# Constants, input norm and first projection of a two-layer trunk in one block, with the norm's scaling done by columns

## The diff under test

The blocks of the constants and of `input_norm` are gone; their work stands at the head of the first layer's `project_and_attend` block. The nine row tiles are loaded first, then the `w_ada` pieces, the first three pieces of `w_in` and the remaining constants. Each tile is normalised, turned and copied unmodulated from PSUM to where the low parts will lie (one half by VectorE, one by ScalarE). The modulation vectors are computed after the turns. Then, for each chunk of 384 tokens and each of the eight column groups, ScalarE writes the scaled and shifted high part, the same value is written in place at full precision (by VectorE for even groups, ScalarE for odd ones), and VectorE subtracts the high part in place. The matmuls of the first piece wait for each column group by itself. The ring for `w_ada` lies where the high parts will lie.

```diff
@@ -253,8 +253,8 @@
-        causal_given = ring_flat[:, 0:2 * P].rearrange("p (d t) -> p d t", d=2)
-        select_given = ring_flat[:, 2 * P:8 * P].rearrange("p (d a n) -> p d a n", d=2, a=3)
+        causal_given = gate_flat[:, 2304:2304 + 2 * P].rearrange("p (d t) -> p d t", d=2)
+        select_given = gate_flat[:, 2304 + 2 * P:2304 + 8 * P].rearrange("p (d a n) -> p d a n", d=2, a=3)
...
-        with nc.Block() as block:
-            @block.sync
-            def _(sp):
-                for k, t in (("ident", ident[:, :]), ("causal", causal_given), ("row_select", select_given),
-                             ("chunk_tables", chunk_tables[:, :]),
-                             ("bias_select", bias_select[:, :, :])):
-                    sp.dma_start(t, I[k]).then_inc(sem("constants_loaded"), 16)
-                sp.wait_ge(sem("constants_loaded"), 5 * 16)
-
...
+                def take_turned_whole(self, dve, v):
+
+                    n = self.vectors[v][1]
+                    dve.wait_ge(self.sem("turned"), self.columns.index(v) + 1)
+                    turned = self.turned_at.rearrange("p (b a r) -> p b a r", b=2, r=32)[:, :, :, 0:2]
+                    to = modT[:, 2 * (n // 3) + n % 3, :, :].rearrange("p (a b) c -> p b a c", b=2)
+                    if n % 3 == 0:
+                        a = dve.tensor_copy(to, turned)
+                    else:
+                        dve.wait_ge(self.sem("gain_loaded"), 16 * len(self.scales))
+                        g = self.gpre[:, v, :].rearrange("p (a b) -> p b a", b=2)
+                        for c in range(2):
+                            a = dve.scalar_tensor_tensor(to[:, :, :, c], turned[:, :, :, c], 1.0, g, ALU.add, ALU.mult)
+                    a.then_inc(self.sem("turned_taken"), 1)
...
-            def input_norm():
...
+                    if l == 0:
+                        w_ada_ring = plain_at("w_ada_first", 8 * D, hT_at).rearrange("p (a n) -> p a n", a=8)
+                        mods = Modulation("mix_mods", ((l, 0), (l, 1)), w_ada_ring, lambda v: ps[:, 6 + v, 0:256], ps[:, 5, 0:256], own,
+                                          place=work[:, 1024:2064])
+                        x, junk = mix, work[:, 0:1024]
+                        ssq, rstd = small[:, 0:NT], small[:, NT:2 * NT]
+
+                    def x_turned(t, r):
+                        return ps[:, t % 2 * 2 + r, 0:4 * P].rearrange("p (k n) -> p k n", k=4)
+
+                    def given(n):
+
+                        return ring[:, n, :, :] if n < 2 else rows_at_lo2[:, :].rearrange("p (k n) -> p k n", k=KD)
+
+                    def given_tile(t, r):
+                        return given(t // 3)[:, 4 * r:4 * r + 4, t % 3 * P:(t % 3 + 1) * P]
+
+                    def streams(n):
+                        return ((0, CW, 0),) if n < 2 else ((0, 2 * P, 0), (2 * P, CW, 1))
+
+                    def first_loads(sp):
+                        sp.dma_start(ident[:, :], I["ident"]).then_inc(sem("first_constants_loaded"), 16)
+                        sp.dma_start(bias_select[:, :, :], I["bias_select"]).then_inc(sem("first_constants_loaded"), 16)
+                        for t in range(NT):
+                            sp.dma_start(x[:, t, :], x_tile(t, x_given)).then_inc(sem(f"in_x_loaded{t}"), 16)
+                        for c in range(mods.ring):
+                            mods.load(sp, c)
+                        mods.load_rows(sp)
+                        for c in range(mods.ring, mods.n * KD):
+                            mods.load(sp, c)
+                        for p in range(3):
+                            load_projection(sp, l, p, sem(f"first_w_loaded{p}"))
+                        for t, k in ((causal_given, "causal"), (select_given, "row_select"), (chunk_tables[:, :], "chunk_tables")):
+                            sp.dma_start(t, I[k]).then_inc(sem("constants_loaded"), 16)
+                        sp.wait_ge(sem("in_turned"), NT)
+
+                    def first_tensor(pe):
+                        pe.wait_ge(sem("first_constants_loaded"), 32)
+                        for t in range(NT):
+                            pe.wait_ge(sem("in_normed"), t + 1)
+                            if t >= 2:
+                                pe.wait_ge(sem("in_copied_dve"), t - 1)
+                                pe.wait_ge(sem("in_copied_act"), t - 1)
+                            for k in range(KD):
+                                mm = pe.transpose(x_turned(t, k // 4)[:, k % 4, :], x[:, t, k * P:(k + 1) * P], ident[:, :])
+                            mm.then_inc(sem("in_turned"), 1)
+                        pe.wait_ge(sem("cond_ready"), 1)
+                        for v in range(2):
+                            for k in range(KD):
+                                mods.multiply_piece(pe, v * KD + k)
+                                if v == 1 and k == 3:
+                                    mods.turn_row(pe, 0)
+                            mods.add_bias(pe, v)
+                        mods.turn_row(pe, 1)
+
+                    def first_scalar(act):
+                        act.dma_start(condT[:, :, :], I["condT"]).then_inc(sem("cond_loaded"), 16)
+                        act.wait_ge(sem("cond_loaded"), 16)
+                        act.activation(cond_e[:, :, :], condT[:, :, 0:2], ACT.Exp, scale=-1.0).then_inc(sem("cond_exp"), 1)
+                        act.wait_ge(sem("small_cleared"), 1)
+                        for t in range(NT + 2):
+                            if t < NT:
+                                act.wait_ge(sem(f"in_x_loaded{t}"), 16)
+                                act_step(act.activation(junk, x[:, t, :], ACT.Square, accum_out=ssq[:, t:t + 1]))
+                                act.sem_inc(sem("in_squared"), 1)
+                            if t >= 2:
+                                act.wait_ge(sem("in_turned"), t - 1)
+                                act.copy(given_tile(t - 2, 1), x_turned(t - 2, 1)).then_inc(sem("in_copied_act"), 1)
+                        mods.take_row(act, 0)
+                        mods.take_row(act, 1)
+
+                    def first_high(act, n):
+                        for k in range(KD):
+                            src = given(n)[:, k, :]
+                            for a, z, c in streams(n):
+                                scale, shift = modT[:, 1, k, c:c + 1], modT[:, 0, k, c:c + 1]
+                                i = act.activation(hi[:, k, n * CW + a:n * CW + z], src[:, a:z], ACT.Identity, bias=shift, scale=scale)
+                            if k % 2:
+                                act_step(i)
+                                for a, z, c in streams(n):
+                                    scale, shift = modT[:, 1, k, c:c + 1], modT[:, 0, k, c:c + 1]
+                                    i = act.activation(src[:, a:z], src[:, a:z], ACT.Identity, bias=shift, scale=scale)
+                            i.then_inc(sem("in_high"), 1)
+
+                    def first_pool(pool):
+                        pool_step(pool.memset(small[:, :], 0.0))
+                        pool.sem_inc(sem("small_cleared"), 1)
+                        pool_step(pool.memset(minus_half[:, :], -0.5))
+                        pool_step(pool.memset(ones[:, :], 1.0))
+                        mods.clear_rows(pool)
+                        for t in range(NT):
+                            pool.wait_ge(sem("in_squared"), t + 1)
+                            pool_step(pool.tensor_scalar(rstd[:, t:t + 1], ssq[:, t:t + 1], 1.0 / D, EPS, ALU.mult, ALU.add))
+                            pool.tensor_tensor(rstd[:, t:t + 1], rstd[:, t:t + 1], minus_half[:, 0:1], ALU.pow).then_inc(sem("in_rstd"), 1)
+
+                    def first_vector(dve):
+                        dve.wait_ge(sem("cond_exp"), 1)
+                        dve_step(dve.tensor_scalar(cond_e[:, :, :], cond_e[:, :, :], 1.0, None, ALU.add))
+                        dve_step(dve.reciprocal(cond_e[:, :, :], cond_e[:, :, :]))
+                        dve.tensor_tensor(condT[:, :, 0:2], condT[:, :, 0:2], cond_e[:, :, :], ALU.mult).then_inc(sem("cond_ready"), 1)
+                        for t in range(NT + 2):
+                            if t < NT:
+                                dve.wait_ge(sem("in_rstd"), t + 1)
+                                dve.tensor_scalar(x[:, t, :], x[:, t, :], rstd[:, t:t + 1], None, ALU.mult).then_inc(sem("in_normed"), 1)
+                            if t >= 2:
+                                dve.wait_ge(sem("in_turned"), t - 1)
+                                dve.tensor_copy(given_tile(t - 2, 0), x_turned(t - 2, 0)).then_inc(sem("in_copied_dve"), 1)
+                        mods.take_turned_whole(dve, 0)
+                        mods.take_turned_whole(dve, 1)
+                        for n in range(3):
+                            for k in range(KD):
+                                src = given(n)[:, k, :]
+                                dve.wait_ge(sem("in_high"), n * KD + k + 1)
```

(78 more changed lines are left out.)

## The computation

```python
def rms_norm(x, g):
    xf = x.astype(jnp.float32)
    y = xf * lax.rsqrt(jnp.mean(xf * xf, axis=-1, keepdims=True) + EPS)
    return (y * g.astype(jnp.float32)).astype(x.dtype)

def modulation(cond, w_ada, b_ada):
    return jnp.split(jax.nn.silu(cond) @ w_ada + b_ada, N_MOD, axis=-1)

def trunk_layer(x, mods, mixer, g_pre_mix, g_post_mix, g_pre_ffn, g_post_ffn, w_up, w_down):
    sh1, sc1, gt1, sh2, sc2, gt2 = mods
    mix_out, extras = mixer(rms_norm(x, g_pre_mix) * (1 + sc1) + sh1)
    x = x + gt1 * rms_norm(mix_out, g_post_mix)
    h = rms_norm(x, g_pre_ffn) * (1 + sc2) + sh2
    x = x + gt2 * rms_norm(squared_relu_mlp(h, w_up, w_down), g_post_ffn)
    return x, extras
...
# in the mixers: split_projection(h @ w_in), then attention, an mLSTM and a neighbourhood attention
```

## Baseline

| what | before |
|---|---|
| median of 3 runs | 3332.3 us (3331.93 to 3332.54) |
| the profiled execution | 3330.81 us, span 3329.0 us |
| TensorE (PE) busy | 3143.5 us, 94% of the span |
| VectorE (DVE), ScalarE (ACT), GpSimd (POOL) busy | 1337.7, 1526.8, 1501.1 us |
| granted TensorE clock, mean | 0.977 |

### Profiler output for the unedited kernel

One profiled execution on the slowest core, in us unless ns is written; L12 is line 12 of the kernel. 1 busy time (PEld: TensorE's weight loads), 2 busy tenths in 40 slices (PEclk: granted clock), 3 DMA queues, 4 the chain that ended last, 5 costly groups with the idle time before them and its releaser, 6 DMA issues. The chain is left out here.

```text
span 3329.0 us, 50128 instructions
## 1 busy us (share of the span) xinstructions
PE 3143.5 (94%) x19554; PEld 2823.7 (85%) x19554; DVE 1337.7 (40%) x2206; ACT 1526.8 (46%) x3040; POOL 1501.1 (45%) x850
## 2 busy tenths in 40 slices
PE   4999999988999999999979998999899999999998
PEld 2999988767799989989969998987678999999997
DVE  3164377766721241141123435776665113113112
ACT  4223455555644454454442234655556444444443
POOL 1352101136755565565544320021476556556554
PEclk6999999999999999999989999999899999999999
DMA  5223502575544444444431353046554444445443
GB/s 189 80 73 103 149 17 85 192 273 159 164 125 125 144 141 125 145 139 127 146 104 38 91 131 99 17 142 206 164 183 133 127 146 146 125 125 163 125 127 114
DMA packets 359690, 433.35 MB, mean 130 GB/s; under 512 B 35512, under 2 KB 291272, under 8 KB 358944
## 3 DMA queue, kind: packets, MB, share of 16 engines
q1 hardware_dynamic: 359312, 430.01, 41.5%
q10 hardware_dynamic: 144, 0.13, 0.0%
HBM read 375.50 MB, written 54.58 MB: 129 GB/s over the span
## 5 line engine op out<-in xcount | busy, mean ns | idle before, releaser
L2499 POOL TENSOR_TENSOR w_lo<-w_raw,w_hi 128x1024 fp32r<-128x1024 f32 x432 | 1055.6, 2445 | 704.5 <-ACT w_hi L2419 704.5
L2419 ACT CAST w_hi<-w_raw 128x1024 fp32r<-128x1024 f32 x432 | 453.5, 1050 | 906.6 <-PE ps L2369 538.9
L2529 DVE TENSOR_TENSOR u_lo<-mix,u_hi 128x384 fp32r<-128x384 f32 x192 | 270.9, 1411 | 1187.1 <-ACT u_hi L2430 1187.0
L2367 PE MATMUL ps<-h_hi,w_hi 128*128 128x384 f32 x1536 | 518.2, 337 | 5.3 <-ACT mix L2426 5.3
L2369 PE MATMUL ps<-h_hi,w_lo 128*128 128x384 f32 x1536 | 517.5, 337 | 0.0
L2368 PE MATMUL ps<-h_lo,w_hi 128*128 128x384 f32 x1536 | 516.6, 336 | 0.0
L2384 PE MATMUL ps<-w_hi,u_hi 128*128 128x512 f32 x1152 | 455.2, 395 | 0.0
L2386 PE MATMUL ps<-w_hi,u_lo 128*128 128x512 f32 x1152 | 454.8, 395 | 0.0
L2385 PE MATMUL ps<-w_lo,u_hi 128*128 128x512 f32 x1152 | 453.9, 394 | 0.0
L1316 PE MATMUL ps<-h_hi,p_w_hi 128*128 128x384 f32 x960 | 330.9, 345 | 22.1 <-POOL p_w_lo L1600 22.1
L1318 PE MATMUL ps<-h_hi,p_w_lo 128*128 128x384 f32 x960 | 324.0, 337 | 0.0
(11 more groups left out here) (298 smaller groups left out, 5112.6 us busy)
## 6 DMA issues: line engine op xcount, KB each, us to landing
w_raw<-in_w_ffn_up SPq DMA_DIRECT2D x192, 512.0 KB, 4.1
w_raw<-in_w_ffn_down SPq DMA_DIRECT2D x192, 512.0 KB, 3.2
ring<-in_w_ada SPq DMA_DIRECT2D x80, 512.0 KB, 5.4
w_raw<-in_w_in SPq DMA_DIRECT2D x34, 512.0 KB, 4.1
out_y_sample<-x SPq DMA_DIRECT2D x32, 512.0 KB, 2.9
w_raw<-in_w_out SPq DMA_DIRECT2D x30, 512.0 KB, 3.3
x<-out_y_sample SPq DMA_DIRECT2D x24, 512.0 KB, 4.4
w_raw<-in_w_out SPq DMA_DIRECT2D x36, 256.0 KB, 4.6
```

The lines of the kernel that those rows point to most:

```text
L2367: pe.matmul(ps[:, 6, 0:CW], wh[:, k, :], hi[:, k, cc], start=(k == 0), stop=False)
L2419: act.copy(w_hi[:, i % 3, :], raw[:, i % 3, :]).then_inc(sem("piece_hi"), 1)
L2499: pool.tensor_tensor(w_lo[:, i % 3, :], raw[:, i % 3, :], w_hi[:, i % 3, :].bitcast(F32), ALU.subtract).then_inc(sem("piece_lo"), 1)
L2529: dve.tensor_tensor(u_lo[:, j % 2, m, :], square[:, i % 2, :], u_hi[:, j % 2, m, :].bitcast(F32), ALU.subtract).then_inc(sem("m_u_lo"), 1)
```

## On the chip

Change in run time: -0.56%.

The changed kernel takes 3315.11 us (median of 4 runs, 3310.87 to 3317.48) against 3332.42 us before (4 runs, 3331.93 to 3337.1): ratio 0.9944, 95% interval 0.9926 to 0.9961, 17.3 us less by the medians. The profiled execution took 3310.87 us with a span of 3309.1 us.

The account below looks back on a forecast made before the run. The first 100 us were held by stages following one another, afterwards by ScalarE's column work: columns at 51, 26 us of steps, third job ending near 84.5 against 99.8. That is 15 us less, 3317 us, range 3308 to 3325.

Parts of the forecast that it names:

- the third job would end 15 us earlier: Start of the kernel: third projection job ends near 84.5 us against 99.8, and all later work only moves forward.
- Rows turned by about 26 us: Start of the kernel: ScalarE's square, readout and copy per row tile put the last turned tile near 26 us.
- Sixteen modulation pieces (of `w_ada`) at 1.28 us each: TensorE after the turns: pieces take 20.5 us, biases and turns about 4; columns at 51, some 5 later than before.
- Column work (36 steps that scale and shift) of 26 us on ScalarE: ScalarE after the modulation columns: 0.57 us per 384-column step, 0.82 per split pair, with waits 26 us in all.
- The third job starts near 80: TensorE: first job's turn awaits an eviction issued after all columns and a 2.0 us gate-weight copy; third job ends near 84.5.
- The strongest way to be slower: Turned tiles 6 us later and VectorE's 36 column operations at 1.41 us: third job over about 109, 3341 us; slower 0.03.

## Looking back

### Why the prediction was right

The prediction was 3317 us (3308 to 3325) for a kernel that took 3315.11 us against 3332.42 before. A projection job is the product of a 128-column piece of `w_in` with 384 tokens; ScalarE evicts its result from PSUM, and TensorE later turns what was evicted. The prediction reckoned that the third job would end 15 us earlier and that everything behind it would move with it. The third job was evicted 19.3 us earlier, and the lead held to the end of the profiled span (19.9 us); by the medians the kernel gained 17.3 us.

The main cause of the outcome: work that stood in a row at the start of the kernel now lies beside other work, in three parts of about equal size, each measured by undoing it alone and reading when the fourth job was evicted (84.96 us in the changed kernel, 104.26 before).

| undone in the changed kernel | fourth job evicted | later by | first load of the mask table | later by | median us | below the kernel before of its set |
|---|---|---|---|---|---|---|
| nothing | 84.96 | | 377.8 | | 3315.11 | 17.3 |
| constants back in a block of their own | 91.72 | 6.8 | 384.4 | 6.6 | 3322.49 | 12.1 |
| modulation vectors back ahead of the rows | 90.96 | 6.0 | 383.8 | 6.0 | 3323.32 | 11.2 |
| first job waits for all columns | 90.49 | 5.5 | 383.3 | 5.5 | 3319.93 | 14.6 |

The three add up to 18.3 of the 19.3 us, each read from one trace and good to about 1 us; none is most of it. That sum is not a proof that nothing else is in it: the old chain of tile by tile modulation (from 45.9 us to the first matmul at 85.2) was not put back by itself.

What lies behind the start adds differences of its own. The loads of the mask table of the three runs, in the order of the table (first and last start):

```profile
L1310 SPq DMA_DIRECT2D rows_at_lo<-in_outside x2: 737/740/742, 384.4 to 2025.7; - x2
L1304 SPq DMA_DIRECT2D rows_at_lo<-in_outside x2: 708/709/710, 383.8 to 2024.1; - x2
L1299 SPq DMA_DIRECT2D rows_at_lo<-in_outside x2: 718/724/731, 383.3 to 2022.0; - x2
```

Near 380 us they stand as much later as the fourth job did, but near 2020 us 10.8, 9.2 and 7.1 us later than in the changed kernel (2014.9). Between the two loads the same code took 1637.1 us there and 1638.7 to 1641.3 here; no edit at the start explains that, and its cause stays open.

Point by point:

- *Rows turned by about 26 us.* The last turn ended at 25.4 (24.31 and 1.06). Right.
- *Sixteen modulation pieces (of `w_ada`) at 1.28 us each, so the modulation vectors stand as columns at 51.* This is the step that was off: they stood at 43.4. The 1.28 us from piece to piece before was read as TensorE's own time, but it was the pace of the loads: the row that gave it ends its 0.20 us of idle time with a DMA, a piece of 512 KB in 1.28 us is 410 GB/s, and the windows of before show about that rate. In the changed kernel eight pieces that lay ready took 3.66 us, 0.46 each, with a granted clock of 1.00; a piece that came alone showed 0.64 to 1.08 us busy, also less than 1.28. The second eight waited again, for loads that were issued only from 26.0 us on, after the first piece had been used: they ran from 29.69 to 41.1, which is no faster than 1.28 each. The windows of before (busy us by engine, granted clock, DMA share, GB/s), in the stretch of the pieces:

```profile
15.00:25.00 10.00, 7.06 (x56) 1.59 (x56) 0.00 (x0) 1.04 (x2) 0.00 (x0) 1.00 1.02 397
25.00:35.00 10.00, 4.32 (x32) 0.81 (x32) 3.77 (x5) 4.98 (x10) 5.46 (x10) 0.59 1.03 409
```

  The DMA share of 1.02 and 1.03 beside a TensorE that seems 70% and 43% busy says which of the two sets the pace.
- *Column work (36 steps that scale and shift) of 26 us on ScalarE.* It took 27.5 (43.45 to 71.00, a weight copy of 1.0 included). The 24 steps of 384 columns followed each other at 0.65 us on average, against 0.57 estimated, and the 12 split pairs at 0.92 against 0.82.
- *The third job starts near 80 because the turn of the first job stands ahead of it and needs an eviction that ScalarE issues last.* It started at 73.98, after 11.97 us of idle time on TensorE that ended with that eviction. The mechanism was right; the start came 6 us earlier because the columns did. The job then took 6.5 us to its eviction in place of the 4.5 reckoned with, as its first 4.3 us ran at the lower clock (below). With that eviction alone moved ahead of the third chunk's columns the third job was evicted at 73.3 in place of 80.5, and the fourth 5.4 us earlier.
- *The strongest way to be slower: VectorE's column operations at 1.41 us, as beside a busy GpSimd.* The subtractions took 0.56 us. GpSimd was busy in only 4.7 of the 27.5 us, with two subtractions of its own, and none of VectorE's subtractions ran under them; two of its scalings did (below).

So two errors ran against each other. The columns stood 7.6 us sooner than reckoned; the column work took 1.5 us longer and the third job 2.0. The job was evicted 4.0 us sooner than reckoned (80.46 against 84.5), so its gain was 19.3 us and not 15. That the forecast lay within 2 us of the median is in part luck: the errors cancelled in part, and the median gained 2 us less than the mark, which the traces do not explain. Half of the 38.5 us by which the first matmul moved was lost again in the first three jobs: they spanned 33.7 us (46.72 to 80.46) where they had spanned 14.5, of which 12.0 are idle time that ended with one eviction, and 7.2 of these came back when that eviction alone was moved.

### What to carry to other kernels

A first matmul that starts early is worth only as much as the job at which the engines are back in step: look for the first operation in TensorE's order that needs an engine still busy with the overlapped work, here a turn behind 27 us of ScalarE. Before a row's duration is used as the price of an engine, look at the DMA share of the same stretch; equal spacing at full DMA share was the price of the load here. Undo the parts of a combined change one at a time and compare a mark early in the trace: good to about 1 us, it resolved parts of 5 to 7 us where the runs of one kernel spread by 3 to 7 us.

### What the runs showed of the hardware

A ScalarE step with scale and bias read per partition took 694 ns for 384 columns, and 532 ns on average for equal numbers of 256 and 128 columns. The Trainium skill, page "ScalarE: Activation LUTs", section "What ACT_TABLE_LOAD costs", gives 186 ns and 0.833 ns a column, with 93 ns more for each operand read per partition; an estimate from it, with two such operands, is 692 ns for 384 columns and a mean of 532 for the pair. The trace agrees.

VectorE's single-source scaling of 384 columns took 0.47 us, but 1.79 and 2.01 us the two times it began under a GpSimd subtraction (at 44.19 and 52.89 us). Timeline of the changed kernel, GpSimd and VectorE around the second case, and one of the plain ones:

```profile
52.32 2.36 POOL L1621 TENSOR_TENSOR p_w_lo<-w_raw,p_w_hi 128x1024 fp32r<-128x1024 f32 x1 [6.55 <-ACT p_w_hi L1483]
```

```profile
52.89 2.01 DVE L1174 TENSOR_SCALAR ring<-ring,modT 128x384 f32<-128x384 f32 x1 [0.99 <-ACT h_hi L1135]
...
55.88 0.47 DVE L1174 TENSOR_SCALAR ring<-ring,modT 128x384 f32<-128x384 f32 x1
```

It ended 0.2 us after GpSimd did (54.90 against 54.68). The Trainium skill, page "SBUF — State Buffer", section "SBUF: two separate sides", says that of two instructions which need the two engines' shared port pair, the one that starts first holds it for its whole length and the other is fully blocked; these lines agree as far as they go, though the 0.2 us left after GpSimd's end is less than the 0.47 us of a scaling by itself.

After the 12 us of idle time TensorE's clock was at its lower level: the windows of the changed kernel show 0.50 (1.2 GHz) granted from 65 to 75 us, and the third job's matmuls followed each other at 0.32 us until 78.3 us, the later ones at 0.17. The job took 6.5 us, the one after it, at the upper level throughout, 4.5.

```profile
65.00:75.00 10.00, 1.57 (x6) 1.57 (x7) 5.48 (x13) 9.16 (x18) 1.93 (x1) 0.50 0.43 93
```
